# The opening of a FoX layer reordered, with loads spread and part of the HGRN2 drain on other engines, in an eight-core encoder trunk

**Trace summary.** The page is one execution under the profiler, slowest core; times in us unless marked ns, Lnnn a source line. Parts: engine busy times, 40 slices in busy tenths (PEclk is TensorE's granted clock), DMA queues, the critical chain, the costliest instruction groups (busy, mean ns, idle before and its releaser), DMA issues.

```text
span 3345.2 us, 48389 instructions; the slowest of 8 cores (3334.7 to 3345.2 us)
## 1 busy us (share of the span) xinstructions
PE 3243.0 (97%) x17328; PEld 1575.1 (47%) x17328; DVE 1429.7 (43%) x1963; ACT 1249.4 (37%) x1889; POOL 621.0 (19%) x913
## 2 busy tenths in 40 slices
PE   6999999999999999999999999999999998999998
PEld 2454444444465544444445544444445654444443
DVE  4644331112778871111375535111147887511116
ACT  4566621001577641101246665110126776210013
POOL 1211310000333340000241123000022333200003
PEclk9999999999999999999999999999999999999999
DMA  5011231121122213122111030321211222321212
GB/s 143 13 23 24 36 57 33 34 49 32 19 44 35 45 23 66 30 43 41 29 22 21 11 51 12 58 41 34 39 26 28 40 36 39 57 38 29 48 26 101
DMA packets 41863, 131.99 MB, mean 39 GB/s; under 512 B 4400, under 2 KB 4528, under 8 KB 41616
## 3 DMA queue, kind: packets, MB, share of 16 engines
q0 software_dynamic: 32688, 111.46, 19.4%
q1 hardware_dynamic: 6832, 13.24, 1.2%
q10 hardware_dynamic: 2112, 4.19, 0.4%
HBM read 231.74 MB, written 8.59 MB: 72 GB/s over the span
## 4 chain that ended last, share of the span: by engine, by line
PE 92%; DVE 2%; ACT 2%; issue 2%; DMA 1%; POOL 0%; ACTq 0%; DVEq 0%; POOLq 0%; SPq 0%
PE ps L494 34%; PE ps L438 13%; PE ps L513 12%; PE ps L630 9%; PE ps L531 5%; PE ps L585 3%; PE ps L625 3%; PE ps L603 3%; PE ps L553 3%; PE ps L475 2%; PE ps L565 2%; DMA ring<-ab_cx 1%; DMA xT_sb<-xT 1%; PE ps L522 0%; PE ps L655 0%
## 5 line engine op out<-in xcount | busy, mean ns | idle before, releaser
L494 PE MATMUL ps<-hT_sb,ring 128*128 128x512 bf16 x5248 | 1134.0, 379 | 0.0
L494 PEld LDWEIGHTS ps<-hT_sb,ring 128*128 128x128 bf16 x5248 | 513.6, 98 | 619.1
L752 ACT ACTIVATE U<-ps 128x2048 bf16<-128x2048 f32 x84 | 157.7, 1877 | 1374.0 <-PE ps L494 1374.0
L918 DVE TENSOR_TENSOR U<-U,ps 128x2048 bf16<-128x2048 bf16 x84 | 192.2, 2288 | 942.6 <-PE ps L494 922.0
L438 PE MATMUL ps<-U 128*128 128x512 bf16 x1792 | 413.9, 383 | 2.6 <-DVE xT_sb L901 2.6
L786 ACT ACTIVATE U<-ps 128x512 bf16<-128x512 f32 (+3 forms) x640 | 320.6, 533 | 193.4 <-PE ps L585 182.1
L513 PE MATMUL ps<-U,ring 128*128 128x512 bf16 x1792 | 387.4, 379 | 0.0
L630 PE MATMUL ps<-hT_sb,ring 128*128 128x512 bf16 x1536 | 359.6, 379 | 3.0 <-ACT U L811 2.9
L727 ACT ACTIVATE U<-xT_sb 128x512 f32<-128x512 f32 (+1 forms) x288 | 177.8, 627 | 287.2 <-DVE xT_sb L901 253.4
L438 PEld LDWEIGHTS ps<-U 128*128 128x128 bf16 x1792 | 175.6, 98 | 212.4 <-issue 11.3
L513 PEld LDWEIGHTS ps<-U,ring 128*128 128x128 bf16 x1792 | 175.3, 98 | 211.4
(11 more groups left out here) (128 smaller groups left out, 2890.8 us busy)
## 6 DMA issues: line engine op xcount, KB each, us to landing
ring<-ffn_in POOLq DMA_DIRECT2D x88, 512.0 KB, 5.2
ring<-ffn_out POOLq DMA_DIRECT2D x16, 896.0 KB, 7.3
U<-ffn_out POOLq DMA_DIRECT2D x16, 512.0 KB, 9.6
ring<-c_v POOLq DMA_DIRECT2D x16, 512.0 KB, 5.2
yT<-xT_sb SPq DMA_DIRECT2D x16, 512.0 KB, 2.9
ring<-ab_att POOLq DMA_DIRECT2D x8, 768.0 KB, 8.8
xT_sb<-xT ACTq DMA_DIRECT2D x4, 1024.0 KB, 23.0
xT_sb<-xT SPq DMA_DIRECT2D x4, 1024.0 KB, 28.5
```

What stands on the lines that cost most here:

```text
L494: mm = nc.tensor.matmul(ps[:, 4 * up + t, :], lhsT=w[:, kc, c0:c0 + 128], rhs=hT[:, kc, t * 512:(t + 1) * 512], start=(kc == 0), stop=(kc ...
L918: nc.vector.tensor_tensor(out=v4(unit(hc_slot(hc))), in0=v4(st), in1=ps[:, 4:8, :], op=ALU.mult).then_inc(mul_done.sem, mul_done.one((k, h ...
```

**Old kernel.**

| | before |
|---|---|
| median of 3 runs (lowest, highest) | 3345.0 us (3342.02, 3977.31) |
| profiled execution, its own time | 3346.99 us |
| span in the profile, slowest core (core 5) | 3345.2 us |
| spans of the 8 cores | 3334.7 to 3345.2 us |
| granted TensorE clock, mean of a core | 0.986 to 0.990 |
| TensorE (PE) busy | 3243.0 us (97%) |
| VectorE (DVE) busy | 1429.7 us (43%) |
| ScalarE (ACT) busy | 1249.4 us (37%) |
| GpSimd (POOL) busy | 621.0 us (19%) |

**Reference program.**

```python
for layer in range(4):
    h = rms_norm(x, norm_mix[layer])
    x = x + (fox_conv_layer if layer % 2 == 0 else hgrn2_layer)(h, ...)
    h = rms_norm(x, norm_ffn[layer])
    x = x + swiglu(h, ffn_w_in[layer], ffn_w_out[layer])
return rms_norm(x, final_norm)

# fox_conv_layer
proj = h @ w_in                                    # q, k, v, f_logit, u_b, u_c, u_x
c = cumsum(log_sigmoid(f_logit + f_bias))          # along the sequence, per head
a_out = softmax(q.k / 8 + c[t] - c[s], causal) @ v
b_out = u_b * causal_depthwise_conv3(u_c * u_x)
return concat(a_out, b_out) @ w_out

# hgrn2_layer, per head, in chunks
o = recurrence(q, k = 1 - f, v, log f)
o = o * rsqrt(mean(o * o) + eps) * head_norm * silu(g_out)
return o @ w_out
```

**Modification.** First tile: x of tile 0 is loaded in four pieces of two channel blocks, two on SyncE's and two on ScalarE's queue, and the first attention weights are issued only once the first piece has landed. Opening of k = 0: q, k and v of tile t come first, then the norm of tile t+1, then the convolution of tile t. The forget gates of all four tiles are taken in one go, each tile's 8 rows at its own 32-aligned PSUM partitions; Exp, Ln and the cumulative sum then run on 512 positions in 104 partitions, and the sums of earlier tiles are carried over by small VectorE operations. At k = 4, q of tile 0 comes ahead of the tail of the layer before. `feed` issues one load at a time within the attention sweep and the output steps that follow with a lag. In the last HGRN2 head the copy of the turned keys goes from VectorE to ScalarE, and the product with the output gate goes to GpSimd for quarters 0 to 2.

```diff
 class ScalarE:
     def setup(self):                       # SyncE likewise with pieces 0 and 2
-        for t in range(4):
+        for i in (1, 3):
+            done = x_first[i]
+            nc.scalar.dma_start(
+                out=xT[:, 2 * i:2 * i + 2, 0:512],
+                in_=xT_d[i * 256:(i + 1) * 256, 0:512].rearrange("(a p) s -> p a s", p=128)
+            ).then_inc(done.sem, done.dma(0))
+        for t in range(1, 4):
...
     def square(self, n, t, c):
-            self.wait_ge(x_in[2 * t + c // 4], 0)
+            self.wait_ge(x_in[2 * t + c // 4] if t else x_first[c // 2], 0)
...
-        if n == 0 and 8 * t + c >= 4:
-            self.wait_ge(ss_done, (n, *divmod(8 * t + c - 4, 8)))
+        if n == 0 and t:
+            self.wait_ge(ss_done, (n, t - 1, c))
...
+    def hg_turn(self, k, h, q):
+        if h < 7:
+            return
+        n = 4 if q < 3 else 3
+        self.wait_ge(turn_done, (k, h, q))
+        self.wait_ge(update_done, (k, *back(h, q, 2)))
+        nc.scalar.copy(out=quarter(KD0, q % 2)[:, 0:n * 128], in_=b7bf[:, 0:n * 128]
+                       ).then_inc(last_kd.sem, last_kd.one((k, h, q)))
...
 class TensorE:
-    def fox_gate_proj(self, k, t):
+    def fox_gate_proj(self, k):
         w = self.weight(("f", k))
-        self.wait_ge(h_done, (k, t, 7))
-        self.entry(k, t)
+        self.wait_ge(zero_done, k)
+        self.entry(k, 0)
+        for t in range(4):
+            self.wait_ge(h_done, (k, t, 7))
         for kc in range(NKC):
-            mm = nc.tensor.matmul(ps[0:8, t, :], lhsT=w[:, kc, 0:8], rhs=hT[:, kc, t * 512:(t + 1) * 512],
-                                  start=(kc == 0), stop=(kc == NKC - 1))
+            for t in range(4):
+                mm = nc.tensor.matmul(ps[32 * t:32 * t + 8, 0, :], lhsT=w[:, kc, 0:8],
+                                      rhs=hT[:, kc, t * 512:(t + 1) * 512], start=(kc == 0), stop=(kc == NKC - 1))
...
     def qk_proj(self, k, g, what, t, kc, b, before):
+        self.wait_ge(h_done, (k, t, kc))
         if kc == 0:
-            self.wait_ge(h_done, (k, t, 7))
             self.released(k, b, before)
...
 class VectorE:
     def fox_gates(self, k):                # F0, F1, chl: 104 partitions x 512
         nc.vector.tensor_tensor_scan(out=F1, data0=ones1, data1=F0, initial=0.0, op0=ALU.mult, op1=ALU.subtract
...
+        for t in range(3):
+            nc.vector.tensor_copy(out=ends[:, t:t + 1], in_=F1[32 * t:32 * t + 8, 511:512]
+                                  ).then_inc(chl_done.sem, chl_done.one((k, "end", t)))
+        for t in range(1, 3):
+            nc.vector.tensor_tensor(out=ends[:, t:t + 1], in0=ends[:, t:t + 1], in1=ends[:, t - 1:t], op=ALU.add
...
+        for t in range(3):
+            nc.vector.tensor_copy(out=deriv[32 * t + 32:32 * t + 40, DV_CARRY:DV_CARRY + 1], in_=ends[:, t:t + 1]
...
 class Pool:
-    def feed(self):
-        while self.i < len(weights):
+    def feed(self, most=99):
+        for _ in range(most):
+            if self.i == len(weights):
+                return
...
-            if name == ("cx", 0, 0):
+            if name == ("att", 0, 0):
+                self.wait_ge(x_first[0], 0)
+            if name == ("att", 0, 1):
                 self.wait_ge(x_in[5], 0)
...
+    def hg_gate(self, k, h, q):
+        if h < 7 or q == 3:
+            return
+        self.wait_ge(hvec_done, (k, "tb", h, q))
+        self.wait_ge(hact_done, (k, "g", h, q))
+        nc.gpsimd.tensor_tensor(out=VO(h, q), in0=quarter(RS0, q % 2, 1, F32), in1=G(h, q), op=ALU.mult
+                                ).then_inc(last_ot.sem, last_ot.one((k, h, q)))
...
 def fox_order(e, k, before):
+    def conv_tile(t):
+        for what in "cxb":
+            e.feed()
+            at_once(conv_group(0, t, what))
+
     if k == 0:
+        e.gate_zero(k)                     # memset of PSUM bank 0 on VectorE
         before.tile(0)
-    for t in range(3):
-        if k == 0:
+        for t in range(3):
+            pair_tile(t)
+            evacuate()
             before.tile(t + 1)
-        e.feed()
-        e.fox_gate_proj(k, t)
-        if k == 0:
-            pair_tile(t)
-        elif t == 0:
-            before.tail()
-    if k:
-        pair_tile(0)
+            conv_tile(t)
+    else:
+        at_once(qk_group(0, "q", 0))
+        before.tail()
+        e.gate_zero(k)
+        at_once(qk_group(0, "k", 0))
+        at_once(v_group(0, 0))
+        pair_tile(1)
     e.feed()
-    e.fox_gate_proj(k, 3)
+    e.fox_gate_proj(k)
     e.fox_gates(k)
     for i in range(2):
         e.aug_ones(k, i)
-    for t in range(3 if k == 0 else 1, 4):
+    for t in range(3 if k == 0 else 2, 4):
         e.feed()
         pair_tile(t)
-    for t in range(4):
-        for what in "cxb":
-            e.feed()
-            at_once(conv_group(0, t, what))
+    for t in range(3 if k == 0 else 0, 4):
+        conv_tile(t)
     evacuate()
...
         e.prob(k, n)
         e.cut(k, n)
-        e.feed()
+        e.feed(1)
```

More of the change, by code:

```diff
@@ L39 @@
 DV_NFB = 48
+DV_ENDS = 50
+DV_CARRY = 53
 NDERIV = 56
@@ L51 @@
 SS_BANKS = [[3, 4] if k == 0 else {"ffn": [6, 7], "fox": [7], "hgrn": [2]}[STAGES[k - 1][0]] for k in range(2 * DEPTH + 1)]
-NORM_UNIT = [20 if k == 0 else {"ffn": 20, "fox": 8, "hgrn": 12}[STAGES[k - 1][0]] for k in range(2 * DEPTH + 1)]
+NORM_UNIT = [18 if k == 0 else {"ffn": 20, "fox": 8, "hgrn": 12}[STAGES[k - 1][0]] for k in range(2 * DEPTH + 1)]
 FOX_STEPS = []
@@ L109 @@
     ffn_gate = ffn_up = ffn_act = ffn_part = nothing
-    fox_gate_proj = fox_gates = conv_proj = conv_evac = aug_ones = nothing
+    gate_zero = fox_gate_proj = fox_gates = conv_proj = conv_evac = aug_ones = nothing
     qk_proj = qk_evac = v_proj = v_evac = gate_rows = nothing
@@ L204, in build @@
         x_in = [signal(f"x_in{i}") for i in range(8)]
+        x_first = [signal(f"x_first{i}") for i in range(4)]
         small_in, const_in = signal("small_in"), signal("const_in")
@@ L229, in build @@
         mul_done, partres_done = signal("mul_done"), signal("partres_done")
+        zero_done = signal("zero_done")
         chl_done, conv_vec = signal("chl_done"), signal("conv_vec")
@@ L239, in build @@
         ke_done, sbf_done, ot_done = signal("ke_done"), signal("sbf_done"), signal("ot_done")
-        last_sbf = signal("last_sbf")
+        last_sbf, last_kd, last_ot = signal("last_sbf"), signal("last_kd"), signal("last_ot")
         ident = cst[:, K_IDENT:K_IDENT + 128]
@@ L298, in used_up @@
                 if what == "f":
-                    return (fgate_done, (k, 3))
+                    return (fgate_done, k)
                 if what == "cx":
@@ L318, in build @@
         aout = [unit(17 + j) for j in range(4)]
-        F0, F1 = unit(17, 2, F32, parts=8), unit(14, 2, F32, parts=8)
-        ones1 = unit(16, 1, BF16, parts=8)
-        chl = unit(10, 3, BF16, parts=8).rearrange("p (a b) -> p a b", a=3)
+        F0, F1 = abuf(14 * 4096, 2048, F32, parts=104), abuf(14 * 4096 + 2048, 2048, F32, parts=104)
+        ones1 = abuf(16 * 4096, 1024, BF16, parts=104)
+        chl = abuf(10 * 4096, 3072, BF16, parts=104).rearrange("p (a b) -> p a b", a=3)
         Zb = abuf(20 * 4096, 2056, F32)
@@ L343, in sq_buf @@
             if n == 0:
-                return abuf(NORM_UNIT[n] * 4096 + ((t * 8 + c) % 4) * 1024, 1024)
+                return abuf(NORM_UNIT[n] * 4096 + ((t * 8 + c) % 8) * 1024, 1024)
             if c == 7:
@@ L350, in rs_buf @@
             if n == 0:
-                return abuf(NORM_UNIT[n] * 4096 + 4096 + (t % 2) * 2048, 2048, F32)
+                return abuf(17 * 4096 + (t % 2) * 2048, 2048, F32)
             more = {"ffn": 14 * 4096, "fox": 21 * 4096 + 2048, "hgrn": 10 * 4096}[STAGES[n - 1][0]]
@@ L361, in out_rhs, with turned_by, gated_by @@
             return VO(j, t)
+        def turned_by(h):
+            return last_kd if h == 7 else kd_done
+        def gated_by(h, q):
+            return last_ot if h == 7 and q < 3 else ot_done
         def back(h, q, n):
@@ L436, in out_group @@
                     else:
-                        self.wait_ge(ot_done, (k, j, t))
+                        self.wait_ge(gated_by(j, t), (k, j, t))
                     mm = nc.tensor.matmul(ps[:, b, :], lhsT=w[:, j, cs], rhs=out_rhs(k, j, t),
@@ L515, in ffn_part @@
                 mm.then_inc(part_done.sem, part_done.one((k, dc)))
-            def fox_gate_proj(self, k, t):
+            def fox_gate_proj(self, k):
                 w = self.weight(("f", k))
-                self.wait_ge(h_done, (k, t, 7))
-                self.entry(k, t)
+                self.wait_ge(zero_done, k)
+                self.entry(k, 0)
+                for t in range(4):
+                    self.wait_ge(h_done, (k, t, 7))
                 for kc in range(NKC):
-                    mm = nc.tensor.matmul(ps[0:8, t, :], lhsT=w[:, kc, 0:8], rhs=hT[:, kc, t * 512:(t + 1) * 512],
-                                          start=(kc == 0), stop=(kc == NKC - 1))
```

(81 more changed lines are left out.)

**Forecast.** The prediction took TensorE to bound nearly the whole span, so only its waits and its own removed work could be won. Gains of 8 + 5 + 5 + 4 = 22 us took 3345 to 3323 us, range 3307 to 3341.

**Outcome.** About level: a run takes 0.27% less time than it did.

The changed kernel takes 3336.55 us (median of 11 runs) against 3346.74 us before: a ratio of 0.9973, 95% interval 0.9963 to 0.9984, so some 9 us faster. (In some executions of every kernel here one die runs at a lower clock; the ratios leave those out, the medians over all runs do not.)

The account below looks back on a forecast made before the run.

Parts of the forecast that it names:

- The first q near 23 us: First FoX opening: holding back attention weights starts the first q matmul near 23 us instead of 36.4, 13 us won.
- Three serial cycles of nearly 19 us: First FoX opening: tile t+1's norm waits behind tile t's evacuation; cycles take nearly 19 us against 12.3 of TensorE work.
- Scores near 96 us: First FoX opening: after three cycles, last tile, gates and convolution, attention scores start near 96 us instead of 104.4.
- the 8 us: First FoX opening: the net gain forecast from scores starting near 96 us, most of the early start being given back.
- Column groups: Second FoX layer's opening: the 32 gate matmuls' four column groups run side by side, winning 5 us.
- Spread loads: Attention sweeps: loads issued spread out take away 5 of the 11.1 us that TensorE waits for GpSimd's cuts.
- HGRN2 drain: HGRN2 stages: the last head's moves to other engines win 4 of the 14.5 us of waits on VectorE.
- The strongest other way: Whole kernel no faster: 22 us cycles, falling clock, scores near 110, gates not overlapping, slower GpSimd gate product; about 3352 us.

**Why the prediction was right and wrong.**

The forecast was a gain of 22 us, as 8 in the first FoX opening, 5 in the second, 5 in the attention sweeps and 4 in the HGRN2 drains. Some 9 us came: the time, 3336.55, lies in the range of 3307 to 3341, but the gain is less than half of the forecast. The main cause is the first opening, which lost 6.8 us (40th score at 145.7 us instead of 138.9) where it was to win 8; all other terms together came out at 13.6 to the 14 forecast, which is luck in part: two of them ran over and the third came to nothing.

The forecast of the opening added up TensorE's steps: a first q at 23 us, three cycles of 19 (q, k and v of one tile, then the norm of the next), and some 16 us for the last tile, the gates and the convolution, so scores near 96. Of the 14.8 us between forecast and result, 3.2 arose in the cycles, 4.7 between the gates and the first score, and 6.8 behind the first score.

- **The first q near 23 us: right.** It came at 23.2 us, with the held-back weights the last to land. VectorE's scaling of tile 0 started at 21.2 us instead of 29.1, so x was in earlier by about the 7 us forecast. (The 36.4 us that the forecast set against the 23 was 37.8.)
- **Three serial cycles of nearly 19 us: right in kind, 1 us short each.** They took 20.0 us: the norm of the next tile waits for the evacuation of this tile's q, k and v, and TensorE's clock falls in the gaps (the mean granted clock is 0.66 from 45 to 50 us, and 16 projections of q and k took 5.3 us there instead of 3.6). This eats the early start. With the norm put ahead again q starts 13.4 us later, the cycles take 16.1 us, and the kernel's ratio to before is 0.9975 instead of 0.9973: either order starts the gates at 83 to 85 us. The convolution in the cycles is not what makes them long: with it put behind the gates they still took 19 us.
- **Scores near 96 us: wrong.** They came at 103.9, as late as before (103.8). The forecast counted TensorE's work from the gates on and not what the gates themselves start. With all four gates taken after the last norm, the gates' steps on VectorE stand ahead of a convolution step whose PSUM bank TensorE needs for v of tile 3. It waits 6.0 us for it and then runs v in 3.3 us instead of 1.8, at a mean granted clock of 0.66 from 95 to 100 us. The kernel before had such a wait as well (6.8 us), but with its gates done at 68.2 us instead of 85.1. The way of the gates' sums through HBM ends at about the same time: the first score waited for it on three cores of eight, for 0.8 us at most. No run took the 6.0 us away alone.
- **Nothing was counted between the first score and the first weighing: wrong, and with 6.8 us the largest step that failed.** The constant rows that GpSimd writes into the third and fourth attention buffers wait for the gates' store and take 9.8 us. Before, four tiles of convolution stood behind the gates and covered them; the change left one. Now they stand ahead of GpSimd's first cut (the causal mask on a block of scores): TensorE waits 5.0 us and comes back at half clock, 4.6 us late at the first weighing and 6.8 at the 40th score. With the rows written early that score came 3.6 us sooner (5.2 against the kernel on the same chip whose opening was untouched), and 7.6 sooner where the norm was put ahead as well. With the convolution behind the gates moving the rows won 0.3 us, so it is their lost cover that costs. But that order alone did not bring the 40th score forward (145.4 us): the gaps that the convolution had filled in the cycles then stay empty.
- **None of the orders that were run won the 8 us.** The best of them, with the norm ahead and the rows early, had its 40th score at 139.7 us, still behind the 138.9 of the kernel before.
- **Column groups: right, and a little more.** In the second FoX layer the 32 gate matmuls took 1.9 us of TensorE's time instead of 7.4, each still 379 ns long. The Trainium skill (TensorE: Matmul & The Clock Gate, packing small matmuls) says that such matmuls run side by side, and the trace agrees. With 1.3 us of a wait gone beside it, that opening won 6.6 us where 5 were forecast.
- **Spread loads: 5 forecast, 7.0 measured** (4.1 and 2.9 us in the two sweeps). With all loads at once again the kernel took 3344.60 us and had its 4.1 us wait for a cut back in each sweep.
- **HGRN2 drain: 4 forecast, about none measured** (349.8 and 348.1 us for the two stages before, 349.9 and 347.9 after). The forecast had much of the wait on VectorE in other heads. It lay in the last one and went, 10.7 us down to 0.5, but waits of 5.7 us on ScalarE's key copy and 5.2 us on GpSimd's gate product came in its place. That the moved pieces are the new limit rests on the trace alone; no run undid that part.
- **The strongest other way** (cycles of 22 us, scores near 110, gates not side by side) named the serial cycles and the falling clock rightly and missed the rows and the wait behind the gates too.

What stays open: how much of the 6.8 us the rows cost by themselves. Writing them early won 3.6 us in one setting and 7.6 in another; the row loads, which took 5.3 to 6.3 us to land in those runs while weight loads were issued, then became the next limit. What the first score would gain without the 6.0 us wait ahead of it is not known either.

**What to carry to other kernels.**

When work moves ahead of a step, ask what that work was covering behind it: count the whole chain that the step starts, through every engine and through HBM, against the work that is left behind it, and not only TensorE's sum. Look also at what stands behind the step in each engine's list: here the convolution step that frees a PSUM bank stood behind the gates' steps on VectorE, and TensorE waited 6.0 us for that bank. An earlier start is worth only what the serial cycles after it leave; here, with each cycle waiting for its own evacuation, filling the gap with other work cost nothing, and starting 13.4 us sooner won nothing. Before steps go to another engine, ask whether the wait will only change its name, as it did in the HGRN2 drain.

**What the runs showed of the hardware.**

- Four matmuls of 8 columns and 512 positions, written to PSUM partitions 0, 32, 64 and 96, ran side by side. The groups of instructions of the second FoX layer's opening (1685 to 1745 us) in the kernel before:

```profile
L522 PE MATMUL ps<-hT_sb,ring 128*8 128x512 bf16 x32 | 7.4, 379 | 0.0
```

The same in the changed kernel:

```profile
L538 PE MATMUL ps<-hT_sb,ring 128*8 128x512 bf16 x32 | 1.9, 379 | 0.0
```

- A gap of 5 us in TensorE's work in the opening was followed by a stretch at a mean granted clock of 0.51. From the first weighing to the 40th score it then took 35.4 us, and 33.2 with the constant rows written early, where the gap is gone: the stretch behind the gap took 2.2 us more.
- A GpSimd memset of 6 partitions by 2048 bf16 took 1.80 us, and one of 128 partitions by 1024 took 0.96 to 1.17: with twice the row length, six partitions took longer than 128.
